# Head sums and forget logits in four groups of 32 output partitions, rows over heads from four row groups

**Trace summary.** The page is one execution under the profiler, slowest core; times in us unless marked ns, Lnnn a source line. Parts: engine busy times, 40 slices in busy tenths (PEclk is TensorE's granted clock), DMA queues, the critical chain, the costliest instruction groups (busy, mean ns, idle before and its releaser), DMA issues.

```text
span 2882.8 us, 41255 instructions
## 1 busy us (share of the span) xinstructions
PE 2851.3 (99%) x17984; PEld 2456.9 (85%) x17984; DVE 1590.1 (55%) x1321; ACT 1164.0 (40%) x952; POOL 70.5 (2%) x130
## 2 busy tenths in 40 slices
PE   8999999999999999999999999999999999999998
PEld 8999888888888888888889999998788888888887
DVE  5757554544555554454447667876664545454445
ACT  4345443333443333333335443433444333333333
POOL 0000000000000000002002000010000000000000
PEclk9999999999999999999999999999999999999999
DMA  6555556666555555555556544400355555555554
GB/s 223 165 162 186 163 161 190 190 194 192 184 189 190 189 189 189 189 189 190 191 195 220 171 136 159 149 3 33 111 181 190 189 190 189 189 189 189 190 194 170
DMA packets 257441, 501.09 MB, mean 174 GB/s; under 512 B 12288, under 2 KB 17739, under 8 KB 256923
## 3 DMA queue, kind: packets, MB, share of 16 engines
q1 hardware_dynamic: 257307, 499.06, 53.4%
HBM read 496.74 MB, written 2.10 MB: 173 GB/s over the span
## 4 chain that ended last, share of the span: by engine, by line
PE 96%; DVE 3%; ACT 0%; issue 0%; DMA 0%; SPq 0%; DVEq 0%; ACTq 0%
PE psum L724 23%; PE psum L726 23%; PE psum L725 23%; PE psum L709 5%; PE psum L712 5%; PE psum L711 5%; PE psum L1164 2%; DVE weight_lo L1934 1%; PE psum L775 1%; PE psum L1039 0%; PE psum L663 0%; PE psum L1024 0%; PE psum L890 0%; PE psum L910 0%; PE psum L900 0%; DVE rw_gram L2566 0%
## 5 line engine op out<-in xcount | busy, mean ns | idle before, releaser
L1934 DVE TENSOR_TENSOR weight_lo<-weight_raw,weight_hi 128x2048 fp32r<-128x2048 f32 x460 | 1054.2, 2292 | 1088.7 <-ACT weight_hi L1470 1088.1
L1470 ACT ACTIVATE weight_hi<-weight_raw 128x2048 fp32r<-128x2048 f32 x460 | 881.6, 1916 | 1495.8 <-PE psum L726 1210.0
L724 PE MATMUL psum<-weight_hi,h_both 128*128 128x512 f32 x1856 | 724.9, 391 | 0.0
L726 PE MATMUL psum<-weight_hi,h_both 128*128 128x512 f32 x1856 | 722.5, 389 | 0.0
L725 PE MATMUL psum<-weight_lo,h_both 128*128 128x512 f32 x1856 | 722.1, 389 | 0.0
L726 PEld LDWEIGHTS psum<-weight_hi,h_both 128*128 128x128 f32 x1856 | 348.4, 188 | 72.8
L725 PEld LDWEIGHTS psum<-weight_lo,h_both 128*128 128x128 f32 x1856 | 348.6, 188 | 71.3
L724 PEld LDWEIGHTS psum<-weight_hi,h_both 128*128 128x128 f32 x1856 | 348.5, 188 | 71.3
L709 PE MATMUL psum<-h_both,weight_hi 128*128 128x256 f32 x1408 | 401.6, 285 | 6.8 <-DVE weight_lo L1934 6.7
L711 PE MATMUL psum<-h_both,weight_lo 128*128 128x256 f32 x1408 | 398.4, 283 | 0.0
L712 PE MATMUL psum<-h_both,weight_hi 128*128 128x256 f32 x1408 | 398.3, 283 | 0.0
(11 more groups left out here) (526 smaller groups left out, 2184.1 us busy)
## 6 DMA issues: line engine op xcount, KB each, us to landing
weight_raw<-in_w_in SPq DMA_DIRECT2D x144, 1024.0 KB, 5.4
weight_raw<-in_w_ffn_in SPq DMA_DIRECT2D x88, 1024.0 KB, 5.0
weight_raw<-in_w_ffn_out SPq DMA_DIRECT2D x44, 1024.0 KB, 5.1
weight_raw<-in_ffn_w_gate SPq DMA_DIRECT2D x44, 1024.0 KB, 5.1
weight_raw<-in_ffn_w_up SPq DMA_DIRECT2D x44, 1024.0 KB, 5.2
weight_raw<-in_ffn_w_down SPq DMA_DIRECT2D x44, 1024.0 KB, 5.1
weight_raw<-in_w_out SPq DMA_DIRECT2D x32, 1024.0 KB, 5.2
weight_raw<-in_w_branch_rnn SPq DMA_DIRECT2D x8, 1024.0 KB, 5.1
```

Of the source, the lines that this page charges most:

```text
L724: mm(acc[:, t, :], xh[:, c], wh[:, k, :], start=(start and k == 0), stop=False, skip_group_check=True)
L726: last = mm(acc[:, t, :], xl[:, c], wh[:, k, :], start=False, stop=(stop and k == CK - 1), skip_group_check=True)
L1470: A(hi[j % g.hi][:], raw[j % g.ring][:], ACT.Copy).then_inc(hi_ready, 1)
L1934: V.tensor_tensor(lo[r][:], raw[r][:], hi[j % g.hi][:].bitcast(F32), ALU.subtract).then_inc(lo_ready, 1)
```

**Starting point.**

- time, median of 3 (lowest to highest): 2887.22 us (2885.17 to 2890.31)
- the profiled execution's span: 2882.8 us
- TensorE matmul (PE) busy: 2851.3 us, 99%
- VectorE (DVE) busy: 1590.1 us, 55%
- ScalarE (ACT) busy: 1164.0 us, 40%
- GpSimd (POOL) busy: 70.5 us, 2%
- share of PE in the chain that ended last: 96%
- granted TensorE clock: 9 tenths or more in each of 40 slices

**Computes.**

```python
f_logit + b_forget                                   # forget logits: 8 heads, contraction over the 2048 model columns
x32 * lax.rsqrt(jnp.sum(x32 * x32, axis=-1) + eps)   # kk of the RWKV mixer (heads of 64), q and k of the GDN mixer (heads of 128)
var = jnp.mean(jnp.square(y - mean), axis=-1)        # RWKV group norm, heads of 64
o = o * lax.rsqrt(jnp.mean(o * o, axis=-1) + eps)    # GDN norm, heads of 128
```

**Patch.** Head sums: column tile n (of 8) is summed into PSUM strip n // 2 (32 partitions each) instead of all into one, in the order 0, 2, 4, 6, 1, 3, 5, 7, so that neighbouring matmuls write different strips. Spreading: tile n takes its rows from strip n // 2, in the same order. The forget logits' 16 contraction tiles go round the four strips, giving four partial sums, which VectorE scales and one more fp32 matmul (`forget_total`) adds up, with a matrix `fold` of four identities. The rows and their selector grow from 64 to 128 partitions, the selector's copies by DMA from 3 to 7, and the column masks shrink.

```diff
 def forget_logits():
     for k in range(KT):
-        last = mm(bank(5)[0:4 * H, 0:T], wf2[:, k, :], U[0][:, k, :], start=(k == 0), stop=(k == KT - 1))
+        q = slice(32 * (k % 4), 32 * (k % 4) + 32)
+        last = mm(bank(5)[q, 0:T], wf2[:, k, :], U[0][:, k, :], start=(k < 4), stop=(k >= KT - 4), skip_group_check=True)
+def forget_total():
+    pe.wait_ge(*at_step("f_scaled"))
+    mm(bank(5)[0:4 * H, T:2 * T], fold[:], f_parts[:], start=True, stop=True, skip_group_check=True).then_inc(step("f_total"), 1)
...
             if i == 0 and j == 5:
                 forget_logits()
+            if i == 0 and j == 7:
+                forget_total()
...
+APART = (0, 2, 4, 6, 1, 3, 5, 7)
+def quadrant(n):
+    return slice(32 * (n // 2), 32 * (n // 2) + 32)
-def sums_of_heads(o, cols, src):
-    for n in range(NT):
-        last = mm(o, cols[:, n, :], src[:, n, :], start=(n == 0), stop=(n == NT - 1), skip_group_check=True)
+def sums_of_heads(b, cols, src):
+    for n in APART:
+        last = mm(bank(b)[quadrant(n), 0:T], cols[:, 14 - 2 * n:46 - 2 * n], src[:, n, :], start=(n % 2 == 0), stop=(n % 2 == 1), ...)
-def over_heads(b0, rows, n0=0, n1=NT, heads=sel_r[UP, :], gap=1):
-    for n in range(n0, n1):
-        last = mm(bank(b0 + gap * ((n - n0) // 2))[:, (n % 2) * T:(n % 2 + 1) * T], heads[:, n * P:(n + 1) * P], rows, ...)
+def over_heads(b0, rows, n0=0, n1=NT, gap=1):
+    for n in [x for x in APART if n0 <= x < n1]:
+        last = mm(bank(b0 + gap * ((n - n0) // 2))[:, (n % 2) * T:(n % 2 + 1) * T], sel_r[quadrant(n), n * P:(n + 1) * P],
+                  rows[quadrant(n), :], ...)
...
 # VectorE, first body
+settle(V.tensor_tensor(fold[:], ident[:, 0:32], ident[:, 32:64], ALU.add))
+for q in (2, 3):
+    settle(V.tensor_tensor(fold[:], fold[:], ident[:, 32 * q:32 * q + 32], ALU.add))
 dve.wait_ge(f_logits, 1)
-V.tensor_tensor(f_sums[:], bank(5)[0:4 * H, 0:T], rstd[0:4 * H, :], ALU.mult).then_inc(step("f_raw"), 1)
+V.tensor_tensor(f_parts[:], bank(5)[:, 0:T], rstd[:], ALU.mult).then_inc(step("f_scaled"), 1)
 chunks(in1, 1, 0, 1)
+dve.wait_ge(*at_step("f_total"))
+V.tensor_copy(f_sums[:], bank(5)[0:4 * H, T:2 * T]).then_inc(step("f_raw"), 1)
```

More of the change, by code:

```diff
@@ L145, in build @@
         causal, causal_r = const("causal", [P, P]), at("causal_r", [P, P], causal_at, F32R)
-        low_rows = const("low_rows", [64, 1])
+        ident_r = const("ident_r", [P, P], F32R)
+        low_rows = const("low_rows", [P, 1])
         par1 = const("par1", [P, 316])
@@ L165, in build @@
         wf = const("w_forget", [P, KT, H])
-        ident_r = const("ident_r", [P, P], F32R)
         neg_max = const("neg_max", [P, 4])
@@ L176, in build @@
         wf2 = at("w_forget_rows", [P, KT, 4 * H], TO)
+        fold, f_parts = at("fold_rows", [P, 4 * H], TO + 2 * KB), at("forget_parts", [P, T], TO + 3 * KB)
         probs = at("probs", [P, 2, 384], TO)
@@ L198, in build @@
         sel_at = const_at[0]
[L199 to L202, removed]
+        sel = const("head_rows", [P, 8 * P])
+        sel_r = at("head_rows_r", [P, 8 * P], sel_at, F32R)
+        hsel, hsel_pair = at("head_cols", [P, 6 * H], wf_at), at("head_cols_pair", [P, 6 * H], pair_at)
+        head_rstd, head_rstd_r = at("head_rstd", [P, T], rstd_at), at("head_rstd_r", [P, T], ones_at, F32R)
         chunk_masks = const("chunk_masks", [P, 10, 64])
@@ L254, in build @@
         gn = [at(f"gdn_small{n}", [2 * H, T], HO + 8 * KB + KB * n) for n in range(8)]
-        kk_rows, l2_rows = at("kk_rows", [64, T], ones_at), at("l2_rows", [64, T], ones_at)
-        kk_rows_r, l2_rows_r = at("kk_rows_r", [64, T], row_sums_at, F32R), at("l2_rows_r", [64, T], row_sums_at, F32R)
-        UP = slice(32, 64)
+        kk_rows, l2_rows = at("kk_rows", [P, T], ones_at), at("l2_rows", [P, T], ones_at)
+        kk_rows_r, l2_rows_r = at("kk_rows_r", [P, T], causal_at, F32R), at("l2_rows_r", [P, T], causal_at, F32R)
+        APART = (0, 2, 4, 6, 1, 3, 5, 7)
         l2s = slot("gdn_l2", TO + 16 * KB, (8, T))
@@ L288, in build @@
             "gpsimd": ["rows_cleared", "masks_built", "pair_built", "reset_built", "centre_made", "rw_fm", "eyes_made"],
-            "tensor": ["lora_mm", "lora_turned", "zw_mm", "za_mm", "g_mm", "gd_tok", "kk_sum", "kk_bc", "rk_sum", "gd_l2", "l2_bc",
+            "tensor": ["f_total", "lora_mm", "lora_turned", "zw_mm", "za_mm", "g_mm", "gd_tok", "kk_sum", "kk_bc", "rk_sum", "gd_l2", "l2_bc",
                 "gd_g_rows0", "gd_g_rows1", "gd_gram", "gd_nt0", "gd_nt1", "gd_nt2", "gd_nt3", "gd_qk_gram", "gn_var", "gd_v_t0", "gd_eg", "gd_v_t1", "gd_v_t2",
@@ L294, in build @@
                 "e_prev", "kk_root", "e_plus", "e_minus", "gd_sig_qk", "gd_sq", "gd_l2_root", "gd_sig_v", "gate_kept", "at_kept"],
-            "vector": ["wf_spread", "f_raw", "rnn_out", "rows_rounded", "x_rescaled", "lora_lo", "ab_out", "lora_out", "lora_in", "kk", "r_shifted", "gd_cum",
+            "vector": ["wf_spread", "f_scaled", "f_raw", "rnn_out", "rows_rounded", "x_rescaled", "lora_lo", "ab_out", "lora_out", "lora_in", "kk", "r_shifted", "gd_cum",
                 "gd_tok_out", "l_prev", "gd_scalars", "kk_mean", "kk_rows", "rk", "kk_out", "at_made", "rw_bonus", "gd_cv_qk", "rt_made",
@@ L486, in _ @@
             sp.wait_ge(mix_tables, 2)
-            for r in range(2 * H, 64, 2 * H):
+            for r in range(2 * H, P, 2 * H):
                 sp.dma_start(sel[r:r + 2 * H, :], sel[0:2 * H, :]).then_inc(S("head_rows_copied"), 16)
@@ L568, in keep @@
                                         pattern=pattern, channel_multiplier=cm))
[L570 to L573, removed]
+            for q in range(3, -1, -1):
+                q_rows = low_rows[0:32 * q + 32, :]
+                settle(gp.affine_select(out=q_rows, in_=q_rows, compare_op=ALU.is_ge, fill=-1.0, base=32 * q + 15, pattern=[[0, 1]],
+                                        channel_multiplier=-1))
             sel_rows = sel[0:2 * H, :]
@@ L581, in _ @@
                 settle(gp.memset(m[:], 1.0))
[L582 to L586, removed]
+            thrice = lambda m: m[:].rearrange("p (m r) -> p m r", m=3)
+            settle(gp.affine_select(out=thrice(hsel), in_=thrice(hsel), compare_op=ALU.is_ge, fill=0.0, base=14 * 64,
+                                    pattern=[[0, 3], [-64, 2 * H]], channel_multiplier=1))
+            settle(gp.affine_select(out=thrice(hsel), in_=thrice(hsel), compare_op=ALU.is_ge, fill=0.0, base=63 - 14 * 64,
+                                    pattern=[[0, 3], [64, 2 * H]], channel_multiplier=-1))
             keep(head_ones, 0, [[-CH, P // CH], [0, CH]], 1)
@@ L615, in _ @@
             settle(gp.memset(hsel_pair[:], 1.0))
[L616 to L619, removed]
+            gp.affine_select(out=thrice(hsel_pair), in_=thrice(hsel_pair), compare_op=ALU.is_ge, fill=0.0, base=-14,
+                             pattern=[[0, 3], [1, 2 * H]], channel_multiplier=0).then_inc(step("pair_built"), 1)
             gp.wait_ge(*at_step("r_shifted"))
@@ L1034, in gate_product @@
                 last.then_inc(step("g_mm"), 1)
-            def sums_of_heads(o, cols, src):
-                for n in range(NT):
-                    last = mm(o, cols[:, n, :], src[:, n, :], start=(n == 0), stop=(n == NT - 1), skip_group_check=True)
-                return last
-            def over_heads(b0, rows, n0=0, n1=NT, heads=sel_r[UP, :], gap=1):
-                for n in range(n0, n1):
-                    last = mm(bank(b0 + gap * ((n - n0) // 2))[:, (n % 2) * T:(n % 2 + 1) * T], heads[:, n * P:(n + 1) * P], rows,
-                              start=(n % 2 == 0), stop=True, skip_group_check=True)
+            def quadrant(n):
+                return slice(32 * (n // 2), 32 * (n // 2) + 32)
+            def sums_of_heads(b, cols, src):
+                for n in APART:
+                    last = mm(bank(b)[quadrant(n), 0:T], cols[:, 14 - 2 * n:46 - 2 * n], src[:, n, :], start=(n % 2 == 0), stop=(n % 2 == 1),
+                              skip_group_check=True)
+                return last
+            def over_heads(b0, rows, n0=0, n1=NT, gap=1):
+                for n in [x for x in APART if n0 <= x < n1]:
+                    last = mm(bank(b0 + gap * ((n - n0) // 2))[:, (n % 2) * T:(n % 2 + 1) * T], sel_r[quadrant(n), n * P:(n + 1) * P],
+                              rows[quadrant(n), :], start=(n % 2 == 0), stop=True, skip_group_check=True)
                 return last
@@ L1094, in in2_body @@
                             pe.wait_ge(*at_step("kk_sq"))
-                            sums_of_heads(bank(6)[UP, 0:T], hsel, rw_tmp).then_inc(step("kk_sum"), 1)
+                            sums_of_heads(6, hsel, rw_tmp).then_inc(step("kk_sum"), 1)
                         if i == 3 and j == 5:
                             pe.wait_ge(*at_step("kk_rows"))
-                            over_heads(4, kk_rows_r[UP, :]).then_inc(step("kk_bc"), 1)
+                            over_heads(4, kk_rows_r).then_inc(step("kk_bc"), 1)
```

(44 more changed lines are left out.)

**Predicted.** TensorE was taken to bound the kernel; gains of 9.2 us in head sums, 4.3 us in forget logits and the spreads' share sum to 15 us, with one or two us perhaps returned as waits: 2873.5 us, range 2865 to 2882.

**After the run.** New time over old: 0.9946, so faster.

| | before | after |
|---|---|---|
| time, median of 4 runs (lowest to highest) | 2886.61 us (2885.17 to 2890.31) | 2872.61 us (2870.98 to 2873.71) |
| ratio, with its 95% interval | | 0.9946 (0.9932 to 0.9961) |
| span of the profiled execution | 2882.8 us | 2872.0 us |
| TensorE busy | 2851.3 us | 2838.4 us |

The account below looks back on a forecast made before the run.

Parts of the forecast that it names:

- What bounds the kernel: Around the change, TensorE's matmuls are busy 99% of the span, so time removed there comes off nearly in full.
- The factor: Strips side by side run 3.6 times as fast: a head sum 3.6 to 1.3 us, forget logits 7.1 to 2.3 us.
- The fear of the second record: A 32-column fp32 matmul is two records in one strip; the second may hold back the next strip's first.
- the 10 us that a factor of two was said to give: If second records hold back other strips, the gain is a factor of two and the summed gain about 10 us.
- The spreads: Spreading of rows: two full spreads give 0.5 us each, the norms' halves on two row groups perhaps 0.5 us in all.
- What VectorE gave back: VectorE, working on the same chunks with new waits in its queue, may return one or two us as low-part waits.
- The sum of 15 us: Gains on TensorE: 9.2 us in four head sums, 4.3 us in the forget logits, the rest in the spreads.
- The other side: TensorE reaches the added matmul before VectorE's scaling, or low parts come late, while strips don't overlap: 2892 us.

Follow-up runs that it names:

- the kernel with plain order: The changed kernel with head sums and spreads in the order 0 to 7 and the forget logits strip after strip: 2875.33 us, ratio 0.9956.
- the kernel with the low part first: The changed kernel with the last chunk's low part made ahead of the evacuation of the last body's first strip on VectorE: 2871.80 us, ratio 0.9941.

**Why the prediction was right, and where a term was off.**

**What bounds the kernel.** It was said that TensorE, busy for 99% of the span, sets the time around the change, so that what is taken out of its program comes off the end nearly in full. That held in the main: 17.2 us of its records were removed and the time fell by 14.0 us (2886.61 to 2872.61 us, ratio 0.9946 with interval 0.9932 to 0.9961). Of the 3.2 us that are missing, 2.7 us are found as waits of TensorE for VectorE.

**The main cause.** Fp32 matmuls with 32 output columns that write different strips of 32 PSUM partitions run side by side in the array, four at a time. In the trace of the changed kernel four records start within 0.02 us of each other and the next four 0.22 us later, where before one started every 0.22 us; so the factor is four but for the last record's tail, and a head sum of 16 records went from 3.6 to 1.1 us, the forget logits' 32 from 7.1 to 1.9 us. Each part made its share alone: with the forget logits' part alone the kernel took 2883.71 us, 3.8 us less than before, and with the sums and spreads alone 2878.58 us, 9.0 us less. The Trainium skill, "TensorEngine Tiling (Array Packing)", Key Properties, says that different tiles of the array load weights and multiply in parallel; the trace agrees, with 7.1 / 1.9 = 3.7 times as fast for four strips.

**The factor.** The estimate took a factor of 3.6 from the mixer's matmuls on quarters of the array, with the last record's tail on top, and gave a head sum 1.3 us and the forget logits 2.3 us. They took 1.1 and 1.9 us. In the records the sums gave 10.0 us where 9.2 were forecast, and the forget logits 5.2 less 0.6 for the added matmul, 4.6 where 4.3 were forecast.

**The fear of the second record.** Each such matmul is two records in one strip, and the second might have held back the next strip's first, which would have made the factor two. It does not: in the order that keeps strips together, with four records of a strip in a row, a head sum still took 1.1 us. With the forget logits strip after strip, eight records in a row, the group took 4.6 us instead of 1.9. In its trace a strip's first record starts beside the fifth of the strip before, which reads as if up to three waiting records of a strip let those of other strips pass, and more do not. The interval of the measured gain, 11.3 to 19.6 us, also lies above the 10 us that a factor of two was said to give.

**The spreads.** 1.5 us was forecast and the records shrank by 2.6 us: the two full ones by 0.7 us each and not 0.5, those of the norms by 1.2 us and not 0.5. The forecast had all of the norms' spreads in halves that use two row groups; this is so for the first norm (0.73 to 0.50 us for a half), but the second norm's halves stand back to back and ran as one over four row groups (1.20 to 0.51 us). With all spreads taken from one row group, and the order kept, they were back at 1.2, 1.2 and 2.7 us. About half of this gain was waited away, as the next point says.

**What VectorE gave back.** One or two us were forecast as waits for low parts; 2.7 us came. One wait of 1.5 us for the last chunk's low part is new, at the end of the second layer's input products, where a chain of VectorE and ScalarE had the low part ready 0.9 us ahead of TensorE before the change, and TensorE now comes 2.6 us earlier by the shorter sum. The wait for the last evacuation of the input products (VectorE's copy out of PSUM) grew from 0.2 to 0.9 us and that for `y_lo`, the low part of the mixer's output, from 3.3 to 3.8 us, both behind a spread that became 0.7 us shorter; with the long spreads they measured 0.2 and 3.3 us. That the first is VectorE's queue was shown by making that low part ahead of an evacuation: the wait fell from 1.5 to 0.4 us. The sum of 15 us left these waits out, and the forecast of 2873.5 us, 13.7 below the 2887.22 of before, allowed some 1.3 us for them. The records gave 2.2 us more than the sum (0.8 in the head sums, 0.3 in the forget logits, 1.1 in the spreads) and the waits took 1.4 us more than allowed. The two errors point in opposite ways, so that the forecast came within 1 us of the measured time is in part luck.

**The other side.** That TensorE would stall at the added matmul, or for low parts behind VectorE's two new waits, did not happen. In the changed kernel VectorE had scaled the partial sums at 61.2 us, and the added matmul began at 68.8 us. With the forget logits' part alone TensorE did not wait at all between 55 and 78 us. That VectorE's operations keep their time on four times the partitions held: the reciprocal of `l_rows` took 1.74 us on 32 and 1.75 us on 128.

**What to carry to other kernels.**

A group of small fp32 matmuls that accumulate into one strip of 32 output partitions can be spread over four strips, and then took between a third and a quarter of the time here for the same records (3.6 to 1.1 us and 7.1 to 1.9 us). Where the contraction is 32 deep, the operands can be spread over four row groups, which took 1.2 us to 0.5 us. What follows (a root, a reciprocal, a cast) works on 128 partitions in the time of 32 (the reciprocal of `l_rows` took 1.74 us on 32 and 1.75 us on 128). Put neighbours in the program into different strips: with four records of a strip in a row the order made no difference, with eight it cost 2.7 of the 5.2 us gained. Before counting on the gain, look at what stands in the other engines' queues ahead of TensorE's next operand: each us that TensorE gains there is a us less of slack, and once that is used up the gain turns into a wait.

**What the runs showed that was not expected.**

- Records overtake each other across strips, as the starts read while up to three wait in one: 1.1 us for a head sum in either order, but 4.6 against 1.9 us for the forget logits.
- The granted clock fell to half, its lower level, for 13.7 and 17.1 us in the profiled executions of two of these kernels, at 1699 and 1697 us, in a place where TensorE was busy without a gap: fp32 matmuls of the gate's second factor (16 pairs of records, 1.15 us from pair to pair instead of 0.63), then weight products (0.21 us from start to start instead of 0.12). The view by windows of the kernel with plain order shows it (same columns as before):

```profile
1688.00:1700.00 12.00, 12.00 (x71) 8.73 (x70) 5.81 (x3) 3.83 (x2) 0.00 (x0) 0.97 0.53 175
1700.00:1713.00 13.00, 13.00 (x38) 8.41 (x38) 4.42 (x1) 2.06 (x4) 0.00 (x0) 0.50 0.00 1
1713.00:1720.00 7.00, 7.00 (x60) 7.00 (x60) 1.66 (x1) 1.92 (x1) 0.00 (x0) 1.00 0.38 114
```

  The granted clock is 0.50 for the whole second line. Such a stretch costs a little under half its length (0.09 of each 0.21 us), so that of 17.1 us some 7 us by this estimate. With it the profiled execution of the kernel with the low part first took 2882.19 us, where its three others took 2870.51 to 2872.74. What starts it is not known. Differences of a few us are therefore read from groups and waits here, and not from two spans.
